# First input by single k tiles with products of ones ahead of it, constants replicated and loaded late, token rows among the idle transfers: a hybrid convolution and attention block on 8 cores of a Trainium2

## The chip, the cores and the metric

The kernel runs on the 8 cores of one Trainium2 chip. The cores exchange nothing; each writes its own rows of the output. The time is the device time of the slowest core, in microseconds (us). The engines are called TensorE (PE), VectorE (DVE), ScalarE (ACT), GpSimd (POOL) and SyncE (SP), which issues most of the DMA transfers.

## What is computed

One layer on x of 2048 tokens by 1024 channels, all in float32; cut to what matters:

```python
h = rmsnorm(x, norm_pre_g)
u_c, z_c, q, k, v, z_a, g = split_cols(h @ w_in)          # 1024, 512, 512, 512, 512, 512, 2048 columns
a, b = split(u_c); c = causal_depthwise_conv31(a * sigmoid(b)) + conv_b
y_c = (silu(layernorm(c)) * silu(z_c)) @ w_conv_proj
lam = exp(sum(lambda_q1 * lambda_k1)) - exp(sum(lambda_q2 * lambda_k2)) + 0.2
p = softmax(q1 @ k1.T * s + bias) - lam * softmax(q2 @ k2.T * s + bias)   # 4 heads, block-causal mask
y_a = (rmsnorm(p @ v, subln_g) * 0.8 * silu(z_a)) @ w_attn_proj
mixed = sigmoid(g[0]) * y_c + sigmoid(g[1]) * y_a
out = x + rmsnorm(mixed @ w_out, norm_post_g)
```

## The kernel before

Each core owns two tiles of 128 tokens, and with the 30 tokens ahead of each that the convolution needs (a halo) it works on 316 columns, `OWN_T`. Keys and values it computes for all 16 tiles (`x_cols`, 512 KB a tile, channels on partitions). A float32 product is made of three: both operands are split into a rounded part (`_hi`, ScalarE) and the rest (`_lo`, VectorE subtracts it), and TensorE multiplies hi with hi, lo with hi and hi with lo (`three`, L1692).

The weights of the own columns come in groups A_IN, Z_CONV, QUERY, Z_ATTN, GATE0 to GATE3 and CONV_OUT, each in four chunks of 512 KB. A chunk holds two of the eight k tiles (128 input channels each). They pass through a ring of five slots (`RING`): SyncE issues the load (L534) when TensorE has used the slot's last chunk (`wait_used`), ScalarE rounds it (`split_w`, L729), VectorE subtracts (`split_w`, L1139 in `subtract_high`), TensorE consumes. B_IN, KEY and VALUE have places of their own. Every engine has its program written out by hand, in order; nothing reorders it. Semaphores tie them.

**The start.** ScalarE issues the loads of the own columns (L812 to L816): `own_first` (the norm's gains and k tile 0), k tile 1, then three pairs. SyncE loads the first A_IN chunk in two halves (`load_first`, L517), the other three whole, then B_IN, the constants (`load_constants`, L524), Z_CONV, and x(0), keys, values. TensorE's first products are those of A_IN (L1724): for each pair of k tiles hi hi for both, lo hi for both, hi lo for both, four channel groups each, so 24 products of 316 columns a chunk. Then `sum_squares` (the squares of the own columns, summed by a product with ones), B's products group by group, with `spread_rstd` (the norms turned into a row for all partitions) after the second of four. ScalarE copies them to `rstd_cols` (L835), and VectorE's draining of A (`drain_a`) starts with that.

**The constants.** `small` (taps and convolution constants), `sub_gain` and `lambdas` are three transfers; `lambdas` and `sub_gain` are read once and broadcast to 128 partitions by the DMA. lambda is worked out by two reductions and seven small instructions on VectorE and two exponentials on ScalarE, right behind the splits of B.

**Token rows.** The norm of each of the 16 tiles comes from its rows: `load_rows(t)` (L561) brings 512 KB into one buffer, `rows_early`, for t under 8, and `measure(t)` (ScalarE, L746) squares and sums them. With one buffer `load_rows(t)` waits until tile t - 1 has been measured:

```python
            elif t < EARLY_ROWS:
                sp.wait_ge(ssq_ready, t)
```

SyncE waits there with all that is written behind it, the weight chunks too.

**The taps.** The depthwise convolution of 31 taps is on VectorE, four instructions a tap (`conv_taps`, L1208), written between the splits of the weights.

**The gates.** When a gate group's results are in `gate_piece`, `spill_gates` stores them to DRAM.

Of the kernel before, what the change touches and what calls it, by code (L numbers as in the profile page):

```python
# [7 lines left out]
ALU = mybir.AluOpType  # L8
# [3 lines left out]
P = 128  # L12
# [4 lines left out]
HEAD_DIM = 64  # L17
# [33 lines left out]
EARLY_ROWS = 8  # L51

# [69 lines left out]
def scores_of(s):  # L122
# [5 lines left out]
         (("rstd",), 7), (("b", 2), 6), (("b", 3), 7)]  # L128
# [124 lines left out]
def program(nc, ctx, dram):  # L253
# [12 lines left out]
    sub_gain = fixed("sub_gain", [P, P])  # L266
    small = fixed("small", [P, SMALL])
# [76 lines left out]
    lam_in = mem.at("lam_in", rx + 8 * KB, [P, 4, HEAD_DIM])  # L344
    lam_prod = mem.at("lam_prod", rx + 9 * KB, [P, 2, HEAD_DIM])
# [67 lines left out]
    drained = [sem(f"drained{b}") for b in range(BANKS)]  # L413
    const_loaded, const_set, masks_step = sem("const_loaded"), sem("const_set"), sem("masks_step")
    own_loaded = [sem(f"own_loaded{j}") for j in range(CHUNKS)]
    own_hi_ready, own_lo_ready = sem("own_hi_ready"), sem("own_lo_ready")
    squared_ready, summed_step = sem("squared_ready"), sem("summed_step")
    first_own_loaded, first_w_loaded, first_w_hi = sem("first_own_loaded"), sem("first_w_loaded"), sem("first_w_hi")
# [97 lines left out]
    def _(sp):  # L516
        def load_first():  # L517

            for k in range(2):
                part = slice(k * BANK, (k + 1) * BANK)  # L520
                sp.dma_start(w_raw[0][:, part], dram["w_early"][CHUNKS * A_IN, :, part])\
                    .then_inc((first_w_loaded, w_loaded[0])[k], 16)

        def load_constants():  # L524
            sp.dma_start(lam_in[:, :, :], dram["lambdas"].to_broadcast((P, 4, HEAD_DIM))).then_inc(const_loaded, 16)
            sp.dma_start(small[:, :], dram["small"]).then_inc(const_loaded, 16)
            sp.dma_start(sub_gain[:, :], dram["sub_gain"].to_broadcast((P, P))).then_inc(const_loaded, 16)
# [64 lines left out]
        load_first()  # L592
        for j in range(1, CHUNKS):
            load_stream(A_IN, (j,))
        for j in range(CHUNKS):
            load_b(j)
        load_constants()
# [24 lines left out]
        load_rows(6)  # L622
# [3 lines left out]
        load_rows(7)  # L626
# [77 lines left out]
    def _(act):  # L704
        def split_own(k):

            act.wait_ge(first_own_loaded if k == 0 else own_loaded[k // 2], 16)
            nc.scalar.activation(own_hi[:, k, :], own_raw[:, k, :], ACT.Copy, scale=norm_g[:, k:k + 1])\
                .then_inc(own_hi_ready, 1)
# [8 lines left out]
        def split_first(k):  # L718

            part = slice(k * BANK, (k + 1) * BANK)  # L720
            act.wait_ge((first_w_loaded, w_loaded[0])[k], 16)
            nc.scalar.copy(w_hi[0][:, part], w_raw[0][:, part]).then_inc((first_w_hi, w_hi_ready)[k], 1)
# [45 lines left out]
        def conv_swish():  # L768

            act.wait_ge(const_loaded, 16 * 3)  # L770
# [41 lines left out]
        act.dma_start(own_first, dram["own_first"]).then_inc(first_own_loaded, 16)  # L812
        act.dma_start(own_raw[:, 1, :], dram["own_cols"][:, 1, :]).then_inc(own_loaded[0], 16)
        for j in range(1, CHUNKS):
# [4 lines left out]
        for k in range(2):  # L819
            split_own(k)  # L820
            split_first(k)
        square_own(0)
# [1251 lines left out]
```

## Time and profile before

| | us |
|---|---|
| three runs, median (lowest to highest) | 413.55 (413.54 to 413.99) |
| the profiled execution, its own time | 414.09 |
| its span, first to last instruction, core 4 | 412.3 |
| spans of cores 0 to 7 | 410.0, 409.5, 410.9, 410.2, 412.3, 409.9, 409.7, 411.5 |
| granted TensorE clock of the cores | 0.996 to 0.998 |

The time is that of the slowest core, and 1.8 us of it lie beside the span. Spans count from each core's own first instruction. In a timeline a row is one instruction or some of one kind that follow each other (`x8`), with the start, the time from the first start to the last end, and in brackets the idle time ahead and what ended it. Matmuls overlap: the time between starts tells their pace better than the length of a row. A float32 product of 128 by 128 leaves two records, `x8` stands for four of them. Issues of DMA transfers are rows as well (SPq, ACTq); the transfer goes on after them.

### The profile page before, as it was taken

What the parts mean: (1) busy time and instruction counts of PE and PEld (TensorE: products, weight loads), DVE (VectorE), ACT (ScalarE), POOL (GpSimd) and SP (SyncE); (2) the same over time, 40 slices, a digit from 0 to 9 for tenths busy, and PEclk for the clock granted to TensorE, in tenths of its full rate; (3) what the DMA queues carried; (4) which work ended last, traced back from release to release, by engine and by line L of the source; (5) the groups of instructions that cost most, each with busy time, mean ns of one, the idle gap of its engine ahead of it and who ended that gap; (6) DMA issues with size and microseconds to landing.
All of it is one profiled execution on the core that took longest, in us unless ns stands there. A gap on an engine that the chain in (4) does not pass through costs nothing.

```text
span 412.3 us, 5344 instructions; the slowest of 8 cores (409.5 to 412.3 us)
## 1 busy us (share of the span) xinstructions
PE 394.5 (96%) x2007; PEld 333.2 (81%) x2007; DVE 280.3 (68%) x469; ACT 196.4 (48%) x298; POOL 59.6 (14%) x109
## 2 busy tenths in 40 slices
PE   1999999999999999999999999999999989998994
PEld 1999987888887888888888888888888779797783
DVE  1887977999999729837224162267468989988342
ACT  4857946717664563274044341022044986964120
POOL 0030203602011200300021010200110131322000
PEclk9999999999999999999999999999999999999998
DMA  7999944556798695100484402000110420692011
GB/s 182 309 285 325 349 133 147 209 147 179 273 284 252 243 299 186 53 0 0 105 303 156 172 7 103 6 19 2 51 52 3 163 91 0 205 295 95 21 51 51
DMA packets 18113, 59.85 MB, mean 145 GB/s; under 512 B 1948, under 2 KB 2600, under 8 KB 17960
## 3 DMA queue, kind: packets, MB, share of 16 engines
q1 hardware_dynamic: 17368, 58.21, 43.5%
q10 hardware_dynamic: 720, 1.30, 1.3%
q8 instruction: 16, 0.26, 0.3%
q14 instruction: 9, 0.07, 0.1%
HBM read 55.31 MB, written 4.20 MB: 144 GB/s over the span
## 4 chain that ended last, share of the span: by engine, by line
PE 82%; DVE 5%; issue 5%; ACT 4%; DMA 3%; POOL 1%; SPq 0%; DVEq 0%; POOLq 0%; ACTq 0%
PE banks L1695 54%; PE banks L1798 16%; PE banks L1724 4%; PE banks L1910 3%; PE banks L1768 3%; DVE scores L1311 2%; DMA conv_back<-conv_spill 2%; DMA own_all<-own_first 2%; PE banks L1930 1%; ACT scores L958 1%; DVE probs L1341 1%; DVE late_lo L1139 1%; ACT probs_t L968 1%; ACT late_hi L996 0%; POOL o_rstd L1103 0%
## 5 line engine op out<-in xcount | busy, mean ns | idle before, releaser
L1695 PE MATMUL banks<-kv_hi,x_parts 128*128 128x512 f32 x320 | 99.0, 390 | 0.0
L1695 PEld LDWEIGHTS banks<-kv_hi,x_parts 128*128 128x128 f32 x320 | 59.7, 188 | 12.2
L1695 PE MATMUL banks<-kv_lo,x_parts 128*128 128x512 f32 x160 | 62.3, 389 | 0.0
L1798 PE MATMUL banks<-x_parts,kv_hi 128*128 128x512 f32 x192 | 59.5, 391 | 0.0
L1220 DVE SCALAR_TENSOR_TENSOR conv_out<-conv_in,small,conv_out 128x256 f32<-128x256 f32 x120 | 49.0, 478 | 0.0
L1139 DVE TENSOR_TENSOR w_lo<-w_raw,w_hi 128x1024 fp32r<-128x1024 f32 x36 | 43.2, 1220 | 7.3 <-ACT w_hi L729 7.2
L729 ACT CAST w_hi<-w_raw 128x1024 fp32r<-128x1024 f32 x35 | 36.3, 1049 | 19.7 <-DMA w_raw<-w_early 19.4
L1798 PEld LDWEIGHTS banks<-x_parts,kv_hi 128*128 128x128 f32 x192 | 35.7, 188 | 7.5
L1695 PE MATMUL banks<-w_hi,own_hi 128*128 128x512 f32 x96 | 38.1, 397 | 0.0
L1695 PE MATMUL banks<-w_lo,own_hi 128*128 128x512 f32 x96 | 37.8, 394 | 0.0
L1695 PE MATMUL banks<-w_hi,own_lo 128*128 128x512 f32 x96 | 37.8, 394 | 0.0
L1798 PE MATMUL banks<-x_parts,kv_lo 128*128 128x512 f32 x96 | 37.4, 389 | 0.0
L1139 DVE TENSOR_TENSOR x_parts<-x_raw,x_parts 128x1024 fp32r<-128x1024 f32 x16 | 19.3, 1222 | 23.6 <-ACT x_parts L744 23.6
L1695 PEld LDWEIGHTS banks<-kv_lo,x_parts 128*128 128x128 f32 x160 | 30.0, 188 | 6.3
L802 ACT CAST keys<-k_rows 64x512 fp32r<-64x512 f32 x24 | 14.9, 619 | 36.4 <-DVE k_rows L1282 36.1
L1061 POOL TENSOR_SCALAR mean_sq<-ssq 128x1 f32<-128x1 f32 x16 | 9.7, 607 | 150.4 <-ACT rows_early L749 91.1
L1232 DVE TENSOR_SCALAR values<-banks,value_scale 128x512 f32<-128x512 f32 x16 | 12.0, 749 | 27.0 <-PE banks L1695 17.0
L958 ACT ACTIVATE scores<-scores,neg_max 128x1024 f32<-128x1024 f32 (+1 forms) x16 | 25.2, 1578 | 6.1 <-DVE neg_max L1320 6.1
L744 ACT CAST x_parts<-x_raw 128x1024 fp32r<-128x1024 f32 x16 | 16.8, 1049 | 21.9 <-DMA x_raw<-x_cols 21.9
L1910 PE MATMUL banks<-keys,q_parts 128*128 128x512 f32 x96 | 25.8, 406 | 0.3 <-DVE row_max L1311 0.2
L1291 DVE TENSOR_TENSOR keys<-k_rows,keys 64x512 fp32r<-64x512 f32 x24 | 16.5, 686 | 12.4 <-ACT keys L802 12.1
L1930 PE MATMUL banks<-values,probs_t 128*128 128x128 f32 x192 | 23.1, 275 | 0.0
(180 smaller groups left out, 715.6 us busy)
## 6 DMA issues: line engine op xcount, KB each, us to landing
w_raw<-w_early SPq DMA_DIRECT2D x35, 512.0 KB, 5.8
x_raw<-x_cols SPq DMA_DIRECT2D x16, 512.0 KB, 4.8
late_raw<-w_late SPq DMA_DIRECT2D x12, 512.0 KB, 4.8
kv_raw<-w_early SPq DMA_DIRECT2D x8, 512.0 KB, 15.0
rows_early<-x_rows SPq DMA_DIRECT2D x8, 512.0 KB, 6.1
rows_late<-x_rows SPq DMA_DIRECT2D x8, 512.0 KB, 6.2
b_raw<-w_early SPq DMA_DIRECT2D x4, 512.0 KB, 16.4
gate_spill<-gate_piece SPq DMA_DIRECT2D x4, 512.0 KB, 5.5
```

The costliest lines, as they stand in the source:

```text
L729: nc.scalar.copy(w_hi[slot][:, :], w_raw[slot][:, :]).then_inc(w_hi_ready, 1)
L744: nc.scalar.copy(x_high(t), x_raw[SLOT[t]][:, :, :]).then_inc(x_hi_ready, 1)
L802: nc.scalar.copy(keys[rows, h, m, group_columns(g)], k_rows[rows, n % 2, :]).then_inc(kt_hi_ready, 1)
L958: nc.scalar.activation(row, row, ACT.Exp, bias=neg_max[:, s % 2, m:m + 1], scale=slope(step_head(s)), accum_out=row_sum[:, s, m:m + 1]).th ...
L1139: nc.vector.tensor_tensor(out, raw, high.bitcast(F32), ALU.subtract).then_inc(signal, 1)
L1220: nc.vector.scalar_tensor_tensor(out=dst, in0=src, scalar=taps[:, c, tap:tap + 1], in1=dst, op0=ALU.mult, op1=ALU.add).then_inc(conv_step, 1)
L1291: done = nc.vector.tensor_tensor(keys[low, h, m, group_columns(g)], k_rows[high, n % 2, :], keys[high, h, m, group_columns(g)].bitcast(F32 ...
L1695: done = nc.tensor.matmul(out, a, w, start=first and part == 0, stop=last and part == 2)
L1724: done = nc.tensor.matmul(outs[c], wl if part == 2 else wh, own_lo[:, k, :] if part == 1 else own_hi[:, k, :], start=k == 0 and part == 0, ...
L1798: done = nc.tensor.matmul(out.rearrange("p (a b n) -> p a b n", a=2, b=2), w[:, k, cols], x, start=k == 0 and part == 0, stop=k == KD - 1 ...
L1910: done = nc.tensor.matmul(out[:, half * BANK:(half + 1) * BANK], q_parts[:, s % 2, m, part, :], keys[:, step_head(s), m, block * BANK:(blo ...
L1930: done = nc.tensor.matmul(out[:, 0:P], probs_t[s][:, k, :], values[:, k, step_head(s) * P:(step_head(s) + 1) * P], start=k == 0, stop=k == ...
```

## The change

- The own columns come as single k tiles: `own_first`, k tile 1, and after the table load and the first constant six more issues by ScalarE. All four A_IN chunks come in two halves (`load_halves`) and are rounded in halves (`split_half`). TensorE takes k tile by k tile: hi hi and lo hi of the first, of the second, then hi lo of both.
- Ahead of them TensorE makes 11 float32 products of ones by ones (128 x 128) in a free bank, as soon as ones are set.
- B's first two groups are made side by side, chunk by chunk; `sum_squares` stands ahead of the fourth chunk, `spread_rstd` in the middle of the third group. The squares of pairs 2 and 3 stand behind B's splits. One Z_CONV chunk is split ahead of the norms instead of two.
- `sub_gain` and `small` are one tensor, with `sub_gain` in 128 copies; `lambdas` too is replicated in DRAM. They are loaded behind the values' weights, and lambda is worked out after the convolution's first two taps.
- Rows 2 to 7 are loaded and measured sooner: rows(2) behind QUERY, rows(3), rows(4) behind Z_ATTN, rows(5) behind GATE0(0), rows(6) behind GATE0(1), rows(7) behind GATE1.
- A tap less stands ahead of GATE2, two less from the second chunk of GATE3 on; three come behind CONV_OUT(1).

```diff
+IDLE_PRODUCTS = 11
+FIRST_FREE = BANKS - 1
...
 SyncE
...
+        def load_halves(j):
+
+            for half in range(2):
+                part = slice(half * BANK, (half + 1) * BANK)
+                sp.dma_start(w_raw[j][:, part], dram["w_early"][CHUNKS * A_IN + j, :, part])\
+                    .then_inc((half_loaded[j], w_loaded[j])[half], 16)
...
         def load_constants():
...
+            sp.dma_start(small_all[:, :], dram["small"]).then_inc(const_loaded, 16)
+            wait_filled(sp, ("b", CT - 1))
+            sp.dma_start(lam_in[:, :, :].rearrange("p n d -> p (n d)"), dram["lambdas"]).then_inc(lam_loaded, 16)
...
             if t == 1:
 
                 wait_filled(sp, ("rstd",))
-                sp.wait_ge(lam_step, 2)
...
             load_kv(1, j)
+        load_constants()
         load_x(1)
         load_rows(1)
         load_stream(QUERY)
+        load_rows(2)
         load_x(2)
-        load_rows(2)
+        load_rows(3)
         load_stream(Z_ATTN)
+        load_rows(4)
         load_stream(GATE0, (0,))
+        load_rows(5)
         load_x(3)
-        load_rows(3)
-        load_stream(GATE0, (1, 2, 3))
+        load_stream(GATE0, (1,))
+        load_rows(6)
+        load_stream(GATE0, (2, 3))
         load_stream(GATE1)
-        load_rows(4)
+        load_rows(7)
         spill_gates(0)
         load_stream(GATE2)
-        load_rows(5)
         spill_gates(1)
...
 ScalarE
...
-        for j in range(1, CHUNKS):
-            part = slice(2 * j, 2 * j + 2)
-            act.dma_start(own_raw[:, part, :], dram["own_cols"][:, part, :]).then_inc(own_loaded[j], 16)
...
         act.wait_ge(const_set, 1)
         nc.scalar.activation(coef[:, 0, :], ones[:, 0:2], ACT.Copy)
+        for k in range(2, KD):
+            act.dma_start(own_raw[:, k, :], dram["own_cols"][:, k, :]).then_inc(own_loaded[k], 16)
...
+            for half in range(2):
+                split_own(2 * j + half)
+                split_half(j, half)
+            if j < 2:
+                square_own(j)
+        split_b(0)
+        split_b(1)
+        square_own(2)
+        split_b(2)
+        split_b(3)
+        square_own(3)
+        split_w(Z_CONV, (0,))
         wait_filled(act, ("rstd",))
...
-        split_w(Z_CONV, (2, 3))
+        split_w(Z_CONV, (1, 2, 3))
...
         nc.scalar.activation(z_conv[:, :, :], z_conv[:, :, :], ACT.Silu).then_inc(z_silu, 1)
+        act.wait_ge(lam_step, 2)
+        for j in range(2):
+            nc.scalar.activation(lam[:, 2 + j:3 + j], lam[:, j:j + 1], ACT.Exp).then_inc(lam_exp, 1)
         scale_keys(0)
...
         split_x(3)
+        measure(5)
         split_w(GATE0, (2,))
-        measure(3)
...
         split_w(GATE1, (2, 3))
-        measure(4)
+        measure(6)
...
 VectorE
...
-        conv_taps(18, 20)
+        conv_taps(18, 19)
         split_w(GATE2, (0,))
+        conv_taps(19, 20)
+        split_w(GATE2, (1,))
         conv_taps(20, 21)
-        split_w(GATE2, (1,))
-        conv_taps(21, 22)
         split_w(GATE2, (2,))
-        conv_taps(22, 24)
+        conv_taps(21, 23)
...
 TensorE
...
+        pe.wait_ge(const_set, 1)
+        for _ in range(IDLE_PRODUCTS):
+            nc.tensor.matmul(banks[:, FIRST_FREE, 0:P], ones[:, :], ones[:, :], start=True, stop=True)
+
...
+            for k, part in ((first, 0), (first, 1), (second, 0), (second, 1), (first, 2), (second, 2)):
...
+        for j in range(CHUNKS):
+            if j == CHUNKS - 1:
+                sum_squares()
+            for c in range(2):
+                second_input(c, outs[c], (2 * j, 2 * j + 1))
+        second_input(2, outs[2], range(KD // 2))
+        spread_rstd()
+        second_input(2, outs[2], range(KD // 2, KD))
+        second_input(3, claim(("b", 3))[:, 0:OWN_T], range(KD))
```

Where instructions stand now is shown at three places. The first is ScalarE between the last splits of VALUE and the first chunks of QUERY; `lam` holds lambda's terms. Before:

```order
L766 ACTIVATE b_rows<-b_rows 128x316
L854 ACT_TABLE_LOAD
L854 ACTIVATE z_conv<-z_conv 128x1024
L785 ACTIVATE k_rows<-banks,rstd 128x512
L729 CAST w_hi_106<-w_raw_116 128x1024
L729 CAST w_hi_107<-w_raw_117 128x1024
```

and now:

```order
L770 ACTIVATE b_rows<-b_rows 128x316
L753 ACTIVATE rows_early,ssq<-rows_early 128x1024
L856 ACT_TABLE_LOAD
L856 ACTIVATE z_conv<-z_conv 128x1024
L859 ACT_TABLE_LOAD
L859 ACTIVATE lam<-lam 128x1 x2
L789 ACTIVATE k_rows<-banks,rstd 128x512
L733 CAST w_hi_105<-w_raw_115 128x1024
L733 CAST w_hi_106<-w_raw_116 128x1024
```

A measurement stands ahead of Silu, and the two exponentials with a table load of their own stand ahead of the keys and the query chunks.

The second is SyncE from the last Z_ATTN chunk to the first of GATE2. `w_raw` are the ring's slots, `x_raw` holds x(3), `rows_early` the token rows, `gate_spill` the store of GATE0's results. Before:

```order
L534 DMA w_raw_114<-w_early 128x1024
L558 DMA x_raw_90<-x_cols 128x1024
L573 DMA rows_early<-x_rows 128x1024
L534 DMA w_raw_115<-w_early 128x1024
L534 DMA w_raw_116<-w_early 128x1024
L534 DMA w_raw_117<-w_early 128x1024
L534 DMA w_raw_113<-w_early 128x1024
L534 DMA w_raw_114<-w_early 128x1024
L534 DMA w_raw_115<-w_early 128x1024
L534 DMA w_raw_116<-w_early 128x1024
L573 DMA rows_early<-x_rows 128x1024
L590 DMA gate_spill<-gate_piece 128x1024
```

and now:

```order
L539 DMA w_raw_112<-w_early 128x1024
L577 DMA rows_early<-x_rows 128x1024
L539 DMA w_raw_113<-w_early 128x1024
L577 DMA rows_early<-x_rows 128x1024
L562 DMA x_raw_89<-x_cols 128x1024
L539 DMA w_raw_114<-w_early 128x1024
L577 DMA rows_early<-x_rows 128x1024
L539 DMA w_raw_115<-w_early 128x1024
L539 DMA w_raw_116<-w_early 128x1024
L539 DMA w_raw_112<-w_early 128x1024
L539 DMA w_raw_113<-w_early 128x1024
L539 DMA w_raw_114<-w_early 128x1024
```

The first row is GATE0(0) in the piece before and the last chunk of Z_ATTN in the piece after. Between Z_ATTN and GATE0(2) there stood one load of rows, and now there are three, the third right between GATE0(1), `w_raw_114`, and GATE0(2), `w_raw_115`. Behind the last row shown of now come GATE1(3), rows(7), the spill and GATE2.

The third is ScalarE in the same stretch, before:

```order
L729 CAST w_hi_105<-w_raw_115 128x1024
L744 CAST x_parts<-x_raw_90 128x1024
L729 CAST w_hi_106<-w_raw_116 128x1024
L749 ACTIVATE rows_early,ssq<-rows_early 128x1024
L755 ACTIVATE attn_gate<-banks,own_rstd 128x512 x2
L729 CAST w_hi_107<-w_raw_117 128x1024
L729 CAST w_hi_103<-w_raw_113 128x1024
L729 CAST w_hi_104<-w_raw_114 128x1024
```

and now:

```order
L733 CAST w_hi_104<-w_raw_114 128x1024
L748 CAST x_parts<-x_raw_89 128x1024
L753 ACTIVATE rows_early,ssq<-rows_early 128x1024
L733 CAST w_hi_105<-w_raw_115 128x1024
L759 ACT_TABLE_LOAD
L759 ACTIVATE attn_gate<-banks,own_rstd 128x512 x2
L733 CAST w_hi_106<-w_raw_116 128x1024
L733 CAST w_hi_102<-w_raw_112 128x1024
```

The measurement (L749, now L753) stood behind the rounding of GATE0(2) and stands ahead of it now.

## Rows read from the trace of the kernel before

**Rows 1.** The page's head, then its part 1, busy time and share of the span.

```profile
span 412.3 us, 5344 instructions; the slowest of 8 cores (409.5 to 412.3 us)
PE 394.5 (96%) x2007; PEld 333.2 (81%) x2007; DVE 280.3 (68%) x469; ACT 196.4 (48%) x298; POOL 59.6 (14%) x109
```

**Rows 2.** TensorE's timeline on core 4, first products: start us, length us, what, idle before.

```profile
8.66 2.51 PE L1724 MATMUL banks<-own_hi,w_hi 128*128 128x316 f32 x8 [8.66 <-ACT w_hi L722]
10.96 2.31 PE L1724 MATMUL banks<-own_lo,w_hi 128*128 128x316 f32 x8
13.07 1.46 PE L1724 MATMUL banks<-own_hi,w_lo 128*128 128x316 f32 x8
14.37 1.33 PE L1724 MATMUL banks<-own_hi,w_hi 128*128 128x316 f32 x8
15.53 1.33 PE L1724 MATMUL banks<-own_lo,w_hi 128*128 128x316 f32 x8
```

**Rows 3.** TensorE's timeline on core 4, where four chunks begin.

```profile
63.11 0.48 PE L1695 MATMUL banks<-w_hi,own_hi 128*128 128x512 f32 x1
88.72 0.40 PE L1695 MATMUL banks<-w_hi,own_hi 128*128 128x512 f32 x1
102.62 0.39 PE L1695 MATMUL banks<-w_hi,own_hi 128*128 128x512 f32 x1
108.20 0.39 PE L1695 MATMUL banks<-w_hi,own_hi 128*128 128x512 f32 x1
```

**Rows 4.** One stretch of core 4; engines busy, then granted clock, DMA share, GB/s.

```profile
8.70:13.30 4.60, 4.60 (x17) 4.51 (x18) 3.14 (x5) 3.46 (x7) 0.00 (x0) 1.00 1.00 316
```

**Rows 5.** TensorE's timeline on core 4, eight records of four fp32 products.

```profile
330.51 1.11 PE L1768 MATMUL banks<-ident,probs 128*128 128x128 f32 x8 [0.59 <-ACT probs_t L968]
```

**Rows 6.** ScalarE's timeline on core 4, start of the program.

```profile
1.65 1.69 ACTq L816 DMA_DIRECT2D own_all<-own_cols  x3
7.45 0.56 ACT L708 ACTIVATE own_hi<-own_all 128x316 fp32r<-128x316 f32 x1 [2.57 <-DMA own_all<-own_first]
```

**Rows 7.** VectorE's timeline on core 4.

```profile
34.00 1.67 DVE L1183 TENSOR_TENSOR conv_in<-banks,rstd_cols 128x316 f32<-128x316 f32 x4 [2.28 <-ACT rstd_cols L835]
54.09 1.37 DVE L1215 TENSOR_SCALAR conv_out<-conv_in,small 128x256 f32<-128x256 f32 x4
59.17 2.36 DVE L1139 TENSOR_TENSOR w_lo<-w_raw,w_hi 128x1024 fp32r<-128x1024 f32 x2 [2.11 <-ACT w_hi L729]
```

**Rows 8.** ScalarE's timeline on core 4, the table load for Silu and the keys.

```profile
54.28 1.28 ACT L854 ACT_TABLE_LOAD   x1 [3.59 <-DVE z_conv L1204]
57.51 0.69 ACT L785 ACTIVATE k_rows<-banks,rstd 128x512 f32<-128x512 f32 x1 [0.88 <-PE banks L1695]
```

**Rows 9.** SyncE's timeline on core 4, issues of weight chunks.

```profile
88.91 0.33 SPq L534 DMA_DIRECT2D w_raw<-w_early  x1
91.69 0.33 SPq L534 DMA_DIRECT2D w_raw<-w_early  x1
109.53 0.43 SPq L534 DMA_DIRECT2D w_raw<-w_early  x1
```

**Rows 10.** ScalarE's timeline on core 4; a DMA behind the arrow landed at the start.

```profile
93.72 1.05 ACT L729 CAST w_hi<-w_raw 128x1024 fp32r<-128x1024 f32 x1 [6.39 <-DMA w_raw<-w_early]
96.33 1.05 ACT L729 CAST w_hi<-w_raw 128x1024 fp32r<-128x1024 f32 x1 [0.62 <-DMA w_raw<-w_early]
97.28 1.06 ACT L749 ACTIVATE rows_early<-rows_early 128x1024 f32<-128x1024 f32 x1
111.30 1.05 ACT L729 CAST w_hi<-w_raw 128x1024 fp32r<-128x1024 f32 x1 [1.28 <-DMA w_raw<-w_early]
115.04 1.06 ACT L729 CAST w_hi<-w_raw 128x1024 fp32r<-128x1024 f32 x1 [1.34 <-DMA w_raw<-w_early]
```

**Rows 11.** VectorE's timeline on core 4, eight instructions of two taps.

```profile
99.93 3.25 DVE L1220 SCALAR_TENSOR_TENSOR conv_out<-conv_in,small,conv_out 128x256 f32<-128x256 f32 x8
```

**Rows 12.** DMA issues on core 0, 60 to 112 us: count, KB, median us to landing.

```profile
w_raw<-w_early SPq DMA_DIRECT2D x14, 512.0 KB, 4.2
```

More of the change, by code:

```diff
@@ L265, in program @@
     ones = fixed("ones", [P, P])
-    sub_gain = fixed("sub_gain", [P, P])
-    small = fixed("small", [P, SMALL])
+    small_all = fixed("small_all", [P, P + SMALL])
+    sub_gain, small = small_all[:, 0:P], small_all[:, P:P + SMALL]
     taps = small[:, 0:CT * TAPS].rearrange("p (c t) -> p c t", c=CT)
@@ L716, in square_own, with split_half @@
                 .then_inc(squared_ready, 1)
[L718 to L722, printed above, removed]
+        def split_half(j, half):
+            part = slice(half * BANK, (half + 1) * BANK)
+            act.wait_ge((half_loaded[j], w_loaded[j])[half], 16)
+            nc.scalar.copy(w_hi[j][:, part], w_raw[j][:, part]).then_inc((half_hi_ready, w_hi_ready)[half], 1)
         def split_w(group, chunks=range(CHUNKS)):
@@ L1435, in _ @@
             split_w(A_IN, (j,))
-            add_squares(j)
-        for j in range(CHUNKS):
-            split_b(j)
-        dve.wait_ge(const_loaded, 16 * 3)
-        for j in range(2):
-            nc.vector.tensor_tensor_reduce(out=lam_prod[:, j, :], in0=lam_in[:, 2 * j, :], in1=lam_in[:, 2 * j + 1, :],
-                                           scale=1.0, scalar=0.0, op0=ALU.mult, op1=ALU.add,
-                                           accum_out=lam[:, j:j + 1]).then_inc(lam_step, 1)
+            if j < 2:
+                add_squares(j)
+        split_b(0)
+        split_b(1)
+        add_squares(2)
+        split_b(2)
+        split_b(3)
+        add_squares(3)
         wait_filled(dve, ("ssq",))
@@ new lines, in _ @@
+            first, second = 2 * j, 2 * j + 1
+            for k, part in ((first, 0), (first, 1), (second, 0), (second, 1), (first, 2), (second, 2)):
+                if part == 0:
+                    pe.wait_ge(own_hi_ready, k + 1)
+                    pe.wait_ge((half_hi_ready, w_hi_ready)[k % 2], j + 1)
+                elif part == 1:
+                    pe.wait_ge(own_lo_ready, k + 1)
+                else:
+                    wait_w(A_IN, j)
+                for c in range(CT):
+                    wh, wl = channels(ring_slot(stream_at(A_IN, j)), k, c)
+                    last = k == KD - 1 and part == 2
+                    done = nc.tensor.matmul(outs[c], wl if part == 2 else wh,
+                                            own_lo[:, k, :] if part == 1 else own_hi[:, k, :],
+                                            start=k == 0 and part == 0, stop=last)
+                    if last:
+                        fills(done, ("a", c))
@@ L1751, in spread_rstd, with second_input @@
             fills(done, ("rstd",))
-        sum_squares()
-        for c in range(CT):
-            out = claim(("b", c))
-            for k in range(KD):
+        def second_input(c, out, k_tiles):
+            for k in k_tiles:
                 pe.wait_ge(b_lo_ready, k // 2 + 1)
                 cols = slice((k % 2) * BANK + c * P, (k % 2) * BANK + (c + 1) * P)
-                done = three(out[:, 0:OWN_T], b_hi[k // 2][:, cols], b_lo[k // 2][:, cols],
-                             own_hi[:, k, :], own_lo[:, k, :], k == 0, k == KD - 1)
-            fills(done, ("b", c))
-            if c == 1:
-                spread_rstd()
+                done = three(out, b_hi[k // 2][:, cols], b_lo[k // 2][:, cols], own_hi[:, k, :], own_lo[:, k, :],
+                             k == 0, k == KD - 1)
+            if k_tiles[-1] == KD - 1:
+                fills(done, ("b", c))
+        outs = [claim(("b", c))[:, 0:OWN_T] for c in range(CT - 1)]
+        for j in range(CHUNKS):
+            if j == CHUNKS - 1:
[6 more added lines that the diff above has]
+        second_input(3, claim(("b", 3))[:, 0:OWN_T], range(KD))
         def turn(job, sources, width=P):
@@ L2058 @@
             "own_first": np.ascontiguousarray(np.concatenate([columns(norm_pre_g), own_cols[:, 0, :]], axis=1)),
-            "small": np.ascontiguousarray(np.concatenate([taps, columns(conv_b), columns(conv_ln_g),
+            "small": np.ascontiguousarray(np.concatenate([np.broadcast_to(subln_g, (P, P)), taps, columns(conv_b), columns(conv_ln_g),
                                                           columns(conv_ln_b), position], axis=1)),
```

136 lines of the change are left out of this document (48 added, 88 removed).

## Prediction

> **What bounds the kernel now.** I read the spans of the cores first: the cores span 409.5 to 412.3 us, and core 4, whose page this is, ends last [rows 1]. Its chain sets the time; the core that ends first has 2.8 us of room. Then the busy times: TensorE works 394.5 of 412.3 us [rows 1]. 8.7 of the 17.8 us that are left lie ahead of its first product [rows 2]: the kernel is bound by TensorE, and only what makes TensorE start sooner, run faster or wait counts. Then I went through its timeline, to see which stages have room. In the first 5.7 us it is slow: 24 products from 8.66 to 14.37, where eight at full pace take 1.16 us, so 24 take 3.48 [rows 2]. In the stage of queries and gates each 512 KB chunk of weights gives TensorE 2.78 us of work (seven chunks from 88.72 to 108.20 [rows 3]), and the reader is to see there how little ahead of it the chunks are: a transfer takes 4.6 to 5.5 us, then ScalarE's rounding and VectorE's subtraction follow, and the ring lets SyncE issue it only when TensorE has left the slot.
>
> The sum is made in the profiled execution (414.1 us, 0.5 over the median of 413.55) as a change against it, and is then laid on the median.
>
> **1. The start: clock and order of the first products, -2.2 us.** From 10.96 to 13.07 eight products of 316 columns start 0.264 us apart, from 14.37 to 15.53 0.145 us [rows 2]: that is the 1.2 GHz level and then the 2.4 GHz level, after an engine that had done nothing for 8.66 us. The granted clock of the stretch stands at 1.00 [rows 4], so it is the spacing that shows the level. The time lost is 5.71 - 3.48 = 2.23 us. Eleven fp32 products of ones now run ahead. Four such products (eight records) take 1.11 us at full level [rows 5], so 0.28 each, at half level 0.56 at most: 11 take 3.1 to 6.1 us. They begin at about 1 us, when ones is set, and end by 7.1, ahead of the first real product. That start itself stays: the first input part lands at 7.4 [rows 6], its issue is still ScalarE's first instruction. The other transfers are now six issues of 0.56 us (three took 1.69 [rows 6]), behind a table load of 1.28 and the constant: 1 + 1.3 + 0.2 + 6 x 0.56 = 5.9, or 6.6 from where the table load ends later; both hidden under the 7.4. Halves for the other three chunks and the order hi, lo per k tile cost TensorE nothing: the same products, and after 14.37 it runs at full pace already. Bounds for the part: -2.8 (start 0.6 earlier, by a first part that doesn't share the queue) and +0.6.
>
> A rule that bears on it: the Trainium skill (TensorE: Matmul & The Clock Gate, Part 1) says that the array is throttled by default and after an idle window. The stop between the ones and the first real product is the place where it would bite; it is the first rival below.
>
> **2. Products of B by chunk, squares and the spread of the norms later, 0.** The same number of products; the norms come 12 products later (12 x 0.145 = 1.75 us), so VectorE's chain of conv inputs starts at 34.00 - 2.2 + 1.75 = 33.5 instead of 34.00 [rows 7], with one Z split (1.2) more behind it. Taps 0 and 1 then start at 54.1 - 0.5 + 1.2 = 54.8 [rows 7] and end at about 58, two taps being some 3.2 [rows 11].
>
> **3. Lambda late, +0.7 us, and -0.2.** ScalarE's chain there: table and Silu (1.28 [rows 8], and 1.05 as any pass over 128x1024 [rows 10]) from 54.9 to 57.3, then the table for Exp again 1.28; two exponentials (an estimate from such rows: 0.3 together), the keys 0.6 (a row of 0.69 that overlaps the next [rows 8]), the first query chunk 1.05: 60.5. VectorE's subtraction (two took 2.36 [rows 7]) ends at 61.6. TensorE wants it at 63.11 - 2.2 = 60.9 [rows 3]: 0.7 us of wait. The two later waits there vanish, -0.2. Bounds: 0 (the exponentials wait for nothing and the key projection is late too) and 2.5 (the table twice). The later table load for Silu lies behind a wait that is longer.
>
> **4. Token rows 3 to 6 sooner, +3.1 us.** Here the change puts a wait on SyncE ahead of weights. Rows(6) may only go when ScalarE has measured rows(5), and that now stands behind the splits of GATE0(1) and of x(3); GATE0(2) is issued only behind rows(6). Let a = 88.72, where TensorE begins the second Z_ATTN chunk [rows 3]. GATE0(1) is issued at a + 0.2 [rows 9], lands at a + 5.0; split and x(3)'s split end at a + 7.0, the measurement (1.06 + the read) at a + 8.1 [rows 10]. Then rows(6) and GATE0(2) go at a + 8.6; before it was a + 3.0 [rows 9]. It took 4.6 to land [rows 9, 10], so a + 13.2; rounding a + 14.2, subtraction a + 15.4. TensorE wants the chunk at 102.62 = a + 13.9 [rows 3]: a wait of 1.5. Then VectorE does its two taps (3.2 [rows 11]) and the next split (1.2), so GATE0(3) is ready at a + 19.8, wanted at a + 16.7. Total lag 3.1. The room was 2.6 and 1.1 us; it is used up. Bounds: the median landing of core 0 in this stretch is 4.2 us [rows 12], two transfers in a row sooner by 0.6 and 0.4, so 2.1; 5.5 as at 109.53 [rows 9, 10] for both gives 3.1 + 0.7 + 0.9 = 4.7.
>
> **5. Rows(7) ahead of GATE2, +4.2 us.** The same knot again: rows(7) waits for the measurement of rows(6), behind the split of GATE1(3). With P = 108.20 [rows 3]: GATE1(3) lands at 111.30 [rows 10], split and measurement end at P + 5.3; rows(7), the spill and GATE2(0) are issued by P + 6.1, before at P + 1.3 [rows 9]. 5.5 us to land (109.53 to 115.04 [rows 9, 10]): P + 11.6, ready at P + 13.9, wanted at P + 4 x 2.78 = P + 11.1. A wait of 2.8. GATE2(1) and (2) come with one tap between, 1.6 + 1.2 = 2.8 us, just TensorE's pace; ahead of GATE2(3) stand two taps (3.2 + 1.2 = 4.4 against 2.8), so another 1.4 (as the room is nil). Bounds: landing in 4.2, and GATE1(3) by as much sooner, gives 4.2 - 1.3 - 0.4 = 2.5; the page's median of later chunks 5.8 gives 4.5; 5.2 with both drawn out.
>
> **6. What is gone behind that, -0.4 us.** Rows(5) to (7) no longer stand in the last gate groups and one or two taps move behind CONV_OUT; that saves the small waits there of some 0.2, and as TensorE comes later by 7 us its loads have more time: 0.2 again. Constants in 128 copies: a few hundred KB more in a queue that is not full there: nothing. Bound: -1.6.
>
> Sum: -2.2 + 0.7 - 0.2 + 3.1 + 4.2 - 0.4 = **+5.2 us**: 419.3 for an execution as the profiled one, **418.8** by the median. By its own bounds (-2.8 to 0.6, -0.2 to 2.3, 2.1 to 4.7, 2.5 to 5.2, -1.6 to 0), not all at one end, 415.8 to 421.6.
>
> **The rivals.**
>
> A. The clock has fallen back. The products of ones end at 4 to 7 us, the first real one is at 8.66 [rows 2]: a stop of 2 to 4 us. For it: the engine began at the half level after its stop at the start, and the run has no stop as long in mid-course that shows otherwise. The skill's rule above says the same in kind. Against: only that the stop is a third of the 8.66 us that came before the slow products; I give it 0.17, since nothing here shows a stop of this length. Then the 2.2 us are not won: 418.8 + 2.2 = 421.0.
> B. Faster, the other side: SyncE's new waits cost nothing, as the transfers land sooner. The point where it decides is the landing time: with 3.2 us each instead of 4.6 and 5.0, GATE0(3) is ready at a + 16.7, as wanted; GATE2 needs 4.2 less in its two together, some 3.4 each instead of 5.5. Then only -2.2 + 0.7 - 0.2 - 0.2 = -1.9: 411.7. For it: SyncE's queue holds fewer transfers at that point, so they don't share. Against: the lowest median of the eight cores in the stretch is 4.2 [rows 12].
> C. ScalarE's six issues reach past 7.4 us. An issue took 0.56 us [rows 6]; at 1.0 each they end at about 8.6 and the first split starts 1.2 later, TensorE with it, up to 2.7 if each later tile is late too: 420 to 421.5.
> That the change doesn't do what it says can be left out: the new order is in the instructions, and only the clock could fail it, which is A.
>
> **How the numbers follow.** Main case 0.62 (415.8 to 421.6); A 0.17, slower as well; C 0.07; B 0.14, faster. No change would need waits between these, of about 2 us against 7: 0.04, taken from the main case and B. So faster 0.14, the same (within 0.2%, 0.8 us, about what a measurement of this kernel can tell) 0.04, slower 0.82. The range is 414.8 to 421.6: the main case with a little more at its lower end, where shorter landings lead, and A's middle; B and the far ends of A and C are left out.
>
> **What would show it.** In the profile after: the first 24 real products 0.145 us apart from 8.7 us on (if 0.264: A); ScalarE's first split at 7.4 (if later: C); VectorE's subtraction for the first query chunk at 61.6; GATE0(2) issued 5.6 us later against TensorE's place than before; TensorE waits of 1.5 for GATE0(2) and GATE0(3) each, 2.8 for GATE2(0) and 1.4 for GATE2(3), named by the subtraction (w_lo). If TensorE's row of waits shows no w_lo at all, steps 4 and 5 are wrong and the kernel is faster.

## The result and the profile after

The changed kernel takes 420.41 us (median of 4 runs, 419.31 to 420.98) against 413.73 of the kernel before beside it: a ratio of 1.016 (95% interval 1.0143 to 1.0176), 6.7 us slower. The forecast was 418.8, its range 414.8 to 421.6. In some executions the cores of one die ran at a lower clock and took longer; the ratios here and below leave these out.

The profiled execution took 419.31 us. The spans first, as [rows 1]; the columns are the span and the mean granted TensorE clock:

```profile
core 0: 417.5 us, clock 0.989
...
core 3: 412.1 us, clock 0.999
core 4: 417.1 us, clock 0.989
core 5: 412.9 us, clock 0.994
...
```

The cores fall in two groups, 412 to 413 and 417. In each pair (0 and 1, 2 and 3, and so on) one core is late. It is the one whose first input lands late (here 0, 2, 4 and 7), and which of the two it is changes from run to run. I read on in core 4, a late one as before. TensorE's waits on it (line waited for, us in total, times, longest):

```profile
PE banks L1704 <- DVE w_lo L1142: 5.1, 4, 2.6
PE banks L1733 <- ACT w_hi L726: 3.1, 1, 3.1
```

The weights' subtraction (`w_lo`) now stands in this list with four waits. Before, it did not on core 4. Their places, in TensorE's timeline, and three rows without a wait:

```profile
63.32 0.47 PE L1704 MATMUL banks<-w_hi,own_hi 128*128 128x512 f32 x1 [0.70 <-DVE w_lo L1142]
...
88.66 0.40 PE L1704 MATMUL banks<-w_hi,own_hi 128*128 128x512 f32 x1
...
103.24 0.50 PE L1704 MATMUL banks<-w_hi,own_hi 128*128 128x512 f32 x1 [0.52 <-DVE w_lo L1142]
107.54 0.50 PE L1704 MATMUL banks<-w_hi,own_hi 128*128 128x512 f32 x1 [1.25 <-DVE w_lo L1142]
110.42 0.40 PE L1704 MATMUL banks<-w_hi,own_hi 128*128 128x512 f32 x1
...
124.33 0.62 PE L1704 MATMUL banks<-w_hi,own_hi 128*128 128x512 f32 x1 [2.60 <-DVE w_lo L1142]
...
128.75 0.39 PE L1704 MATMUL banks<-w_hi,own_hi 128*128 128x512 f32 x1
```

The four with brackets are the first chunk of QUERY, GATE0(2), GATE0(3) and GATE2(0). The rows at 88.66 and 110.42 are the places that the prediction calls a and P; the last row is GATE2(1). The brackets count idle time up to the modelled end of the product before; from start to start, against the usual step, the four are 0.9, 0.7, 1.4 and 2.8 us. GATE2(1) comes 4.42 us after GATE2(0), where a chunk lasts 2.78: 1.6 us are lost with no wait at all. The next view says why.

**The clock.** Two stretches at the start and two around GATE2(0) on core 4, as [rows 4]; the third number from the right is the granted clock:

```profile
6.00:9.00 3.00, 0.32 (x1) 0.35 (x2) 0.55 (x1) 1.50 (x3) 0.00 (x0) 0.91 1.00 237
9.00:12.00 3.00, 3.00 (x13) 3.00 (x13) 2.59 (x4) 2.72 (x6) 0.00 (x0) 0.52 1.00 351
...
121.00:124.30 3.30, 0.72 (x4) 0.24 (x3) 1.35 (x2) 2.25 (x3) 0.00 (x0) 1.00 1.02 418
124.30:128.00 3.70, 3.67 (x9) 2.92 (x10) 3.70 (x8) 3.70 (x5) 0.00 (x0) 0.54 0.63 226
```

Up to the end of the gates the clock stood at its half level, 1.2 GHz, twice on this core, and both times behind a stop: 3.1 us between the products of ones and the first real one, and 2.6 us ahead of GATE2(0). TensorE's timeline at the start, as [rows 2], core 4:

```profile
0.98 4.64 PE L1717 MATMUL banks<-ones 128*128 128x128 f32 x22 [0.98 <-POOL summed L1042]
8.68 1.39 PE L1733 MATMUL banks<-own_hi,w_hi 128*128 128x316 f32 x4 [3.06 <-ACT w_hi L726]
9.87 1.26 PE L1733 MATMUL banks<-own_lo,w_hi 128*128 128x316 f32 x4
10.93 1.16 PE L1733 MATMUL banks<-own_hi,w_hi 128*128 128x316 f32 x4
```

and core 5, whose input landed at 5.3 instead of 7.5:

```profile
6.52 0.81 PE L1733 MATMUL banks<-own_hi,w_hi 128*128 128x316 f32 x4 [0.73 <-ACT w_hi L726]
7.17 0.74 PE L1733 MATMUL banks<-own_lo,w_hi 128*128 128x316 f32 x4
```

The ones end at 5.6. On core 5 the next product comes 0.7 us later and runs at full pace, the next group of four 0.65 us behind it (6.52 to 7.17). On core 4 it comes 3.1 us later, and the groups start 1.06 us apart (9.87 to 10.93).

**SyncE's waits.** Its issues, as [rows 9]: rows(6) and GATE0(2); rows(7) and GATE2(0), on core 4. Then ScalarE's rounding of GATE0(2) and of GATE2(0), which start at the landing, as [rows 10].

```profile
95.23 0.33 SPq L577 DMA_DIRECT2D rows_early<-x_rows  x1
95.60 0.91 SPq L539 DMA_DIRECT2D w_raw<-w_early  x2
...
114.27 0.33 SPq L577 DMA_DIRECT2D rows_early<-x_rows  x1
...
115.12 2.97 SPq L539 DMA_DIRECT2D w_raw<-w_early  x3
```

```profile
95.01 0.19 ACT L753 ACTIVATION_READ_ACCUMULATOR rows_early<-rows_early 128x1 f32 x1
100.88 1.05 ACT L733 CAST w_hi<-w_raw 128x1024 fp32r<-128x1024 f32 x1 [5.67 <-DMA w_raw<-w_early]
...
121.88 1.04 ACT L733 CAST w_hi<-w_raw 128x1024 fp32r<-128x1024 f32 x1 [7.64 <-DMA w_raw<-w_early]
```

The measurement of rows(5) ends at 95.2 and rows(6) goes in the same moment, with GATE0(2) right behind it. GATE0(2) is issued at a + 6.9 (a = 88.66 here); before, it was a + 3.0.

### The profile page after: what moved, and what is told of

Its sections match the earlier page's. It is cut to its first block, busy times and chain, and to the rows that moved or that the text cites. A ratio compares the mean times of both kernels' runs of the same rounds, so it can differ in the third digit from the quotient of the medians.

```text
span 417.5 us, 5399 instructions; the slowest of 8 cores (412.1 to 417.5 us)
## 1 busy us (share of the span) xinstructions
PE 400.2 (96%) x2029; PEld 338.3 (81%) x2029; DVE 280.4 (67%) x469; ACT 198.4 (48%) x303; POOL 65.9 (16%) x109
## 4 chain that ended last, share of the span: by engine, by line
PE 70%; DVE 10%; DMA 7%; ACT 6%; issue 4%; POOL 1%; SPq 1%; DVEq 0%; POOLq 0%; ACTq 0%
PE banks L1704 42%; PE banks L1816 16%; PE banks L1733 4%; DMA w_raw<-w_early 4%; PE banks L1928 3%; PE banks L1786 3%; DVE kv_lo L1176 2%; PE banks L1948 2%; DVE w_lo L1142 2%; DVE scores L1314 2%; DMA own_all<-own_first 2%; DMA conv_back<-conv_spill 2%; ACT w_hi L733 1%; ACT scores L962 1%; DVE conv_out L1223 1%
## 5 line engine op out<-in xcount | busy, mean ns | idle before, releaser
L1223 DVE SCALAR_TENSOR_TENSOR conv_out<-conv_in,small_all,conv_out 128x256 f32<-128x256 f32 x120 | 49.0, 477 | 0.0
L733 ACT CAST w_hi<-w_raw 128x1024 fp32r<-128x1024 f32 x32 | 32.5, 1048 | 23.4 <-DMA w_raw<-w_early 23.3
L1064 POOL TENSOR_SCALAR mean_sq<-ssq 128x1 f32<-128x1 f32 x16 | 13.7, 854 | 101.6 <-ACT rows_late L753 59.2
L1704 PEld LDWEIGHTS banks<-w_hi,own_hi 128*128 128x128 f32 x96 | 18.4, 192 | 10.9 <-issue 4.0
L1294 DVE TENSOR_TENSOR keys<-k_rows,keys 64x512 fp32r<-64x512 f32 x24 | 16.5, 687 | 12.4 <-ACT keys L806 12.2
```

The source lines that it names most:

```text
L733: nc.scalar.copy(w_hi[slot][:, :], w_raw[slot][:, :]).then_inc(w_hi_ready, 1)
L1064: nc.gpsimd.tensor_scalar(mean_sq[:, t:t + 1], ssq[:, t:t + 1], 1.0 / D_MODEL, EPS, ALU.mult, ALU.add)\
L1223: nc.vector.scalar_tensor_tensor(out=dst, in0=src, scalar=taps[:, c, tap:tap + 1], in1=dst, op0=ALU.mult, op1=ALU.add).then_inc(conv_step, 1)
L1294: done = nc.vector.tensor_tensor(keys[low, h, m, group_columns(g)], k_rows[high, n % 2, :], keys[high, h, m, group_columns(g)].bitcast(F32 ...
L1704: done = nc.tensor.matmul(out, a, w, start=first and part == 0, stop=last and part == 2)
```

## The experiments

All ratios are to the kernel before, timed beside it on the same chip; in brackets the 95% interval. None of the kernels leaves out any of the computation. The kernels were timed on several chips, and the changed kernel itself stood at 1.016 on one and 1.0138 on another: a difference of 0.2% between ratios from two chips is not one that time alone can show.

### One row load behind its weights, then the other, then both

The first moves rows(6), the second rows(7), the third makes both edits.

```diff
-        load_rows(6)
         load_stream(GATE0, (2, 3))
+        load_rows(6)
```

> The changed kernel with one load moved: rows(6) is issued behind GATE0(3) instead of ahead of GATE0(2). The changed kernel stands at 420.4 (1.016 of before). Theory, SyncE's wait: TensorE's waits of 0.7 ahead of GATE0(2) and 1.4 ahead of GATE0(3) go, 2.1 us, so 418.3; GATE0(2) is issued within 3.5 us of GATE0(1) instead of 6.7. Rival, VectorE's pace: VectorE is busy without a break there, so its splits come no sooner and only the 0.7 goes: 419.7. Rival, the same wait moves on: rows(6), now ahead of GATE1(0), holds GATE1 by what GATE0(2) gains: 420.4.

Measured: 418.69 us, 1.0087 (1.0071 to 1.0103), by the two ratios some 3.0 us under the changed kernel. TensorE's work from 86 to 110 us on core 4 of this kernel and of the changed one, in this order (busy time stands second):

```profile
86.00:110.00 24.00, 24.00 (x107) 19.56 (x106) 23.89 (x42) 13.98 (x17) 3.84 (x4) 1.00 0.62 197
```

```profile
86.00:110.00 24.00, 22.23 (x96) 17.43 (x95) 20.70 (x36) 12.61 (x15) 3.33 (x4) 1.00 0.57 197
```

No wait is left in this stretch. VectorE, which is the third number, was busy for 20.70 us of it in the changed kernel and is for 23.89 now: it had been waiting for the weights too. So the wait was SyncE's, and both rivals fall: VectorE's splits do come sooner, and GATE1 does not wait. The size is 0.9 us more than the theory's 2.1; that is open. The wait ahead of GATE2(0) stayed. On cores 1 and 4 (3.1 and 2.9 us) the half level followed it; on core 2, behind 2.6 us, the clock stayed up, and there the two taps ahead of GATE2(3) show. Its granted clock from 121 to 125 us, and its two waits:

```profile
121.00:125.00 4.00, 3.11 (x14) 2.57 (x15) 4.00 (x8) 4.00 (x6) 0.00 (x0) 1.00 0.66 260
```

```profile
121.89 0.47 PE L1704 MATMUL banks<-w_hi,own_hi 128*128 128x512 f32 x1 [2.62 <-DVE w_lo L1142]
...
131.54 0.50 PE L1704 MATMUL banks<-w_hi,own_hi 128*128 128x512 f32 x1 [1.06 <-DVE w_lo L1142]
```

```diff
-        load_rows(7)
         spill_gates(0)
         load_stream(GATE2)
+        load_rows(7)
...
         split_w(GATE2, (2, 3))
-        measure(7)
         split_w(GATE3, (0, 1))
         gates_out(2)
 
         split_w(GATE3, (2, 3))
+        measure(7)
```

> The changed kernel with rows(7) issued behind GATE2 instead of ahead of it, and measured behind the split of GATE3(3). Theory, SyncE's wait and the clock that it costs: the wait of 2.8 ahead of GATE2(0) goes, and with it the stretch at the half level behind it (1.6 us), 4.4 in all: 416.0; the granted clock stays 1.00 from 86 to 150 us. Rival, the two taps ahead of GATE2(3) and not the clock make the second part: it stays, 1.4 us of wait there, and 417.4 comes out.

Measured: 417.74 us, 1.0064 (1.0036 to 1.0091), some 4.0 us under the changed kernel. No core waits at GATE2 at all, so both the wait and what followed it are gone. The rival's wait of 1.4 did not come, but theory and rival are not apart by this on every core: where the clock fell the second part is its 1.6 us, where it stayed it is the taps' 1.2, as the run before shows. On core 6, the slowest, it is GATE0(2) that now waits 3.3 us (the longest in its row of waits), and this stop too brings the half level (0.91 from 86 to 110 us), so the clock did not stay at 1.00 there as expected.

> Both loads moved, rows(6) behind GATE0(3) and rows(7) behind GATE2. Theory: both waits go, the sum of the two: 420.4 - 2.1 - 4.4 = 413.9, the same as before within 0.3. What is left of the change is the start (-0.7 on the cores that start late) and lambda (+0.9). Rival, they share a resource (VectorE's backlog): less than the sum, 415 or more.

Measured: 414.25 us, 0.9979 (0.9957 to 1.0001), and on another chip, as `rows67_again`, 414.52, 0.9983 (0.9963 to 1.0004). The two gains add up (1.016 - 0.0073 - 0.0096 = 0.999), and the rival falls. Without these two placings nothing that the time can show is left of the cost; lambda's wait of 0.7 us is still there in these traces, set against what the start gives.

> Rows(6) and rows(7) behind, 11 ones, again, as the measure for the next run on the same chip: 0.998 of before within 0.003.

### The products of ones

```diff
-IDLE_PRODUCTS = 11
+IDLE_PRODUCTS = 0
```

> The changed kernel without the products of ones. Theory: on the cores that start late (8.7 us) the clock had fallen back in the stop of 3.1 us, and the ones bring only the 0.7 us by which its stretch at the half level is shorter: +0.7, 421.1; on the cores that start early (6.5) they bring 2.2 or more, which does not set the time unless one of them is then the last: at 413 + 2.2 it is not. Rival, the ones bring nothing to the end, since the waits at the two row loads take up whatever the start gives: 420.4. Rival, the ones hold up the first products on the early cores, and without them these begin at 6.0: no effect on the time either, but seen in the trace.

Measured: 424.24 us, 1.0203 (1.0165 to 1.0241). The theory's 421.1 is 1.018 of before and lies in this interval, the first rival's 1.016 just outside. The last rival falls: the early cores' products begin at 6.5 to 7.1 us, with ones at 6.2 to 6.6. Stage A (TensorE's products of A_IN) took 15.5 to 16.5 us on the four late cores, with ones 15.3 to 15.5. The changed kernel was timed again on another chip, to see whether the chip makes the difference:

> The changed kernel as it is, timed on the same chip as the next three, as their measure: 1.016 of before within 0.003, as on the first chip. If it comes out at 1.020, as the kernel without ones did on another chip, that kernel's +0.4% over the changed one is the chip's and not the ones'.

421.4 us, 1.0138 (1.0111 to 1.0165): it does not come out at 1.020. And the ones were taken from the kernel with both row loads behind, where no later wait hides them:

> The run before without products of ones. Without the waits of the two row loads nothing behind the start can hide what the ones bring. Theory: to the late cores, which set the time, 11 ones bring nothing or up to 0.7 us, since the clock is back at the half level when their first product comes; so 0.998 to 1.000 of before, and stage A on late cores 15.4 to 16 us in both kernels; on the early cores stage A takes 16 instead of 14 and they end 2 us later, at 410, still not last. Rival, the +0.4% of the kernel without ones on the first chip was real: 1.002.

413.66 us, 0.9952 (0.993 to 0.9974), beside 0.9983 with 11 ones on the same chip: without them it is faster if anything, also than the theory's 0.998 to 1.000, and the rival's 1.002 falls. At last the first of them once more:

> The changed kernel without ones, again. The first time it stood at 1.020 of before, the changed kernel at 1.016 and 1.014 on two other chips, yet with rows(6) and rows(7) behind the kernel without ones was the faster by 0.3%. Theory, the ones bring the late cores nothing, and the first figure was that chip's: 1.014 to 1.016 now. Rival, in this kernel the ones do help, by 0.4% or more, as the waits at the row loads are longer without them: 1.020 again.

1.0178 (1.007 to 1.0286): the interval holds theory and rival, and nothing follows from it alone. By stage A 11 ones bring the late cores 0.5 us on average in the changed kernel and 0.1 with both row loads behind (15.4 to 16.6 with them, 15.4 to 16.3 without). Why the kernel without them was 0.3% faster in one place and 0.4% slower in another stays open. The rival of the last run has something for it: without ones the late cores wait 1.1 to 2.0 us ahead of GATE0(2), in the changed kernel 0.5 to 1.0. But in `after_again`, with ones, cores 5 and 7 wait 2.0 and 2.6 us, so it is not shown. Here are TensorE's first products without ones, on the late core 7, and with 11, on core 4 of `rows67_again`:

```profile
8.74 1.39 PE L1733 MATMUL banks<-own_hi,w_hi 128*128 128x316 f32 x4 [8.74 <-ACT w_hi L726]
9.93 1.25 PE L1733 MATMUL banks<-own_lo,w_hi 128*128 128x316 f32 x4
```

```profile
9.07 1.39 PE L1733 MATMUL banks<-own_hi,w_hi 128*128 128x316 f32 x4 [3.71 <-ACT w_hi L726]
10.26 1.25 PE L1733 MATMUL banks<-own_lo,w_hi 128*128 128x316 f32 x4
```

The pace is the same, 1.19 us from the first four to the next in both, 0.66 on the core with 24 ones below, which keeps its clock: after a stop of 3.7 us these first products are no faster than without ones.

The stop is not all. On an early core of `after_again`, core 6, the ones took 5.06 us (4.64 on core 4 of the changed kernel), and the products began at the half pace behind a stop of only 0.9 us:

```profile
0.98 5.06 PE L1717 MATMUL banks<-ones 128*128 128x128 f32 x22 [0.98 <-POOL summed L1042]
6.96 1.39 PE L1733 MATMUL banks<-own_hi,w_hi 128*128 128x316 f32 x4 [0.91 <-ACT w_hi L726]
8.15 1.25 PE L1733 MATMUL banks<-own_lo,w_hi 128*128 128x316 f32 x4
```

The recorded clock reads 1.00 throughout there, as at the start of the kernel before, so it had not come up yet. Core 1 of `rows67_again` shows the same behind 1.0 us, and so does the late core 0 of `after_again` behind 3.0. Eleven ones can be too few as well as too early.

More of them last longer and shorten the stop:

```diff
-IDLE_PRODUCTS = 11
+IDLE_PRODUCTS = 24
```

> Rows(6) and rows(7) behind, as in the run before that stood at 0.998 of before, and 24 products of ones instead of 11. At the half level nine of them take 3.9 us, at the full one 15 take 3.3: they end at about 8.2, 0.5 to 1 us ahead of the first real product of the late cores instead of 3.1 us. Theory, the clock fell back in that stop: now it stays, stage A takes 14.0 us on late cores as on the early ones instead of 15.4 to 16, so -1.4 to -2, 0.994 of before. The early cores start at 8.3 instead of 6.5 and end 1.8 later, at about 409.5, not last. Rival, the half level on late cores has nothing to do with the stop (contention of the pair's transfers feeds them late): stage A stays at 15.4, 0.998.

Measured: 413.18 us, 0.9934 (0.9907 to 0.996). Core 0:

```profile
0.98 7.90 PE L1717 MATMUL banks<-ones 128*128 128x128 f32 x48 [0.98 <-POOL summed L1042]
8.63 0.82 PE L1733 MATMUL banks<-own_hi,w_hi 128*128 128x316 f32 x4
9.29 0.74 PE L1733 MATMUL banks<-own_lo,w_hi 128*128 128x316 f32 x4
```

Full pace from the first product on, on all eight cores. Stage A took 14.1 us here and 14.0 to 14.2 on six others, the spans lie between 408.7 and 411.6, and the two groups of cores are gone. The rival falls: late cores can run at full pace. The 24 ones change two things at once, how long they last and how long the stop is. On core 4 of the changed kernel the record shows the clock falling behind the ones, so there it was the stop; how much each did on the other cores was not taken apart.

The kernel before with the same 24 and nothing else:

> The kernel before with nothing but 24 products of ones ahead of its first product. Theory: its 2.2 us at the half level on the late cores go, and nothing else changes at the start: 411.5 or 0.995 of before. Rival, the ring stage gives some of it back, as it does on the early cores of the kernel before (their lead of 2.7 us at the end of A was 1.2 at the end of the gates): 0.997.

Measured: 414.91 us, 0.9989 (0.9963 to 1.0015). The theory's 0.995 lies outside the interval; the rival's 0.997 lies in it, but the trace shows another reason, at the start. The clock does stay up, but, on core 0:

```profile
11.42 1.31 PE L1728 MATMUL banks<-own_hi,w_lo 128*128 128x316 f32 x8
13.81 1.42 PE L1728 MATMUL banks<-own_hi,w_hi 128*128 128x316 f32 x8 [1.07 <-ACT w_hi L729]
```

At full pace TensorE is through with the first chunk before the second, loaded and rounded as a whole, is there (1.1 us of wait), and stage A takes 15.6 us. Its late cores end stage A at 23.9 to 24.3 us, the kernel before at 23.9 to 25.1, `rows67_ones24` at 22.7 to 23.8. With single k tiles and halves seven of the eight cores had no such wait (core 5 had one of 0.9). So the ones pay at the start where the input comes in small pieces; the times alone, 0.1% here against 0.5% there on different chips, would not show it.

### Lambda

```diff
         measure(1)
+        act.wait_ge(lam_step, 2)
+        for j in range(2):
+            nc.scalar.activation(lam[:, 2 + j:3 + j], lam[:, j:j + 1], ACT.Exp).then_inc(lam_exp, 1)
 
         for c in range(CT):
             wait_drained(act, ("zc", c))
         nc.scalar.activation(z_conv[:, :, :], z_conv[:, :, :], ACT.Silu).then_inc(z_silu, 1)
-        act.wait_ge(lam_step, 2)
-        for j in range(2):
-            nc.scalar.activation(lam[:, 2 + j:3 + j], lam[:, j:j + 1], ACT.Exp).then_inc(lam_exp, 1)
```

On VectorE the two reductions move ahead of the draining of Z_CONV likewise.

> Rows(6) and rows(7) behind, 11 ones, and lambda's reductions ahead of the draining of Z_CONV, its exponentials ahead of Silu, in ScalarE's idle 2.4 us there. Theory, ScalarE's second table load stands in the chain to the first query chunk: the wait of 0.87 us goes, -0.9, 0.996 of before. Rival, VectorE's chain is as late (its taps end at 59.1, then nine small instructions and the split): less than half of it goes, 0.997 to 0.998.

Measured: 413.39 us, 0.9954 (0.9936 to 0.9973), against 0.998 without this edit on two other chips. The gain of 0.3% is hardly larger than what two chips differ by, so it is the trace that has to show it. ScalarE in the changed kernel behind Silu, core 4:

```profile
58.82 1.28 ACT L859 ACT_TABLE_LOAD   x1
60.11 0.29 ACT L859 ACTIVATE lam<-lam 128x1 f32<-128x1 f32 x2
60.31 0.67 ACT L789 ACTIVATE k_rows<-banks,rstd 128x512 f32<-128x512 f32 x1
```

and in this one, core 0:

```profile
52.20 0.30 ACT L855 ACTIVATE lam<-lam 128x1 f32<-128x1 f32 x2
53.43 1.28 ACT L859 ACT_TABLE_LOAD   x1 [0.93 <-DVE z_conv L1207]
54.73 1.06 ACT L859 ACTIVATE z_conv<-z_conv 128x1024 f32<-128x1024 f32 x1
55.70 0.67 ACT L789 ACTIVATE k_rows<-banks,rstd 128x512 f32<-128x512 f32 x1
```

The two table loads are still two, but the first fills idle time, and the keys follow Silu. The wait ahead of the first query chunk is gone on all eight cores, and the rival falls. The edit relieves VectorE too: two of its nine small instructions move ahead, and the seven others no longer wait for the exponentials.

> All three. Theory: the gains add up, -1.4 to -2 and -0.9 on top of 0.998: 0.992 of before, 410.4. Rival, the early cores, which start 1.8 later now, become the last ones, or the ring stage gives back what the start gains: 0.995.

Measured: 412.56 us, 0.9919 (0.989 to 0.9947). The gains add up, and the rival's 0.995 lies just outside. This is the fastest version, 3.4 us under the kernel before and 9 to 10 under the changed one.

## Why the prediction held, and where a step missed

The direction came out by the mechanism that was forecast, and so did most of the size: the two row loads were to cost 7.3 us and cost 6.6. The term for the clock at the start failed, and a named rival took its place. That the total is only 1.6 us off is in part luck, as the errors of the other terms, -0.9 and three times +0.2, nearly cancel. The sums run on core 4 to the end of the gates, the first product behind them, before and now:

```profile
141.74 0.62 PE L1695 MATMUL banks<-kv_hi,x_parts 128*128 128x512 f32 x2
```

```profile
148.22 0.63 PE L1704 MATMUL banks<-kv_hi,x_parts 128*128 128x512 f32 x2
```

- **Step 1, the clock, -2.2.** It failed on the four late cores. Core 4 gained 0.7 (its products of A end at 24.1, before at 24.8); the late cores as a group end them at 23.9 to 24.4, before at 23.9 to 25.1. The early ones gained 2.1 to 2.6 (stage A 14.0 to 14.2 us, before 16.1 to 16.6). Rival A came true where it counts, and it had 0.17. The argument against it, that this stop is shorter than the 8.7 us ahead of the slow products, said nothing about a stop of this length. The Trainium skill's rule (TensorE: Matmul & The Clock Gate, Part 1) is that the array is throttled again after an idle window. Core 4's two stops agree with it, 3.1 and 2.6 us with 0.52 and 0.54 behind them; behind 2.2 us on core 3 of the same run the clock stayed up. With rival A in the sum it would have been 421.0, and 420.4 was measured. That halves and the order per k tile bring nothing was also wrong: at full pace they save up to 1.1 us of wait, as the kernel before with 24 ones shows.
- **Step 2** was mis-sized: the taps start at 56.3, not 54.8. Only step 3 hung on it.
- **Step 3, lambda, +0.7.** Measured 0.9, at 63.3, by ScalarE's chain as forecast: the rounding begins at 60.9. VectorE's nine small instructions, which I had not counted, end at 61.8. Seven of them wait for ScalarE's exponentials, so this chain too hangs on the second table load.
- **Step 4, +3.1.** 2.2 (from GATE0(3)'s 107.54 - 88.66 = 18.9, before 16.7). GATE0(1) landed 3.3 us after its issue and not 4.8, GATE0(2) 5.3 and not 4.6. The chain was right, so GATE0(2) went at a + 6.9 and not a + 8.6; the landings were taken from single rows, and the step's lower bound, 2.1, was nearly reached.
- **Step 5, +4.2.** 4.4. The wait of 2.8 came to the tenth, and that is luck: GATE2(0) was issued at P + 4.7 and not P + 6.1 (P = 110.42), but took 6.8 us to land and not 5.5, so that it was there at P + 11.5, forecast P + 11.6. Its second part holds a slip, too: 4.4 less 2.8 is 1.6, not 1.4. On core 4 that part did not come: in place of the two taps' 1.4 stands the clock behind the stop (1.6), in which VectorE caught up. Where the clock stayed up, as on core 2 of `rows6_behind`, the taps' wait is there, 1.1 in the brackets and 1.2 from start to start.
- **Step 6, -0.4.** -0.2 up to the end of the gates. There the sum stood at +6.5, forecast +5.2. Of the 1.3 more, 1.5 are from the clock at the start and 0.2 each from steps 3, 5 and 6, less 0.9 from step 4; that leaves 0.1.
- **Behind the gates** core 4 gained 1.7 us back; 0.8 of it is a wait for `mixed` that took 1.4 us before and 0.6 now, the rest is open. Core 0 gained next to nothing there (its span is 7.5 longer in all). The profiled run moved by 5.2 us and the median by 6.7. The profiled execution is the fastest of the four of the changed kernel (419.31 us); what the others lost more is not shown.
- **Rival B** fell: the median landings of the cores from 60 to 112 us were 4.6 to 5.7 us, before 4.2 to 5.2, so not shorter. **Rival C** fell: the six issues ended at 6.0, 1.5 us ahead of the first split.

## What to carry to other kernels

A wait on a queue is paid by everything behind it. A load that could come late must not stand ahead of one that can't, if it waits for another engine's work that is itself held up by a late transfer. Here moving two such loads by a few places was worth some 7 us of 420.

Work that only keeps a clock up has to be long enough to bring it up, and has to last until the real work begins on the core where it begins last: here 24 products that ended at most 0.7 us ahead did it, 11 that ended 3 us ahead did not. Count the stops that a change makes, not only the waits: a stop of 2.6 us could cost 1.6 more behind it.

Where cores differ in when they start, measure a gain at the start on the late ones.

## What the runs showed of the hardware

- The length of a stop alone does not tell whether the clock falls. Of TensorE's stops at the start and around the gates, in the traces of all these kernels, none between 0.8 and 1.96 us was followed by a fall of the granted clock, and each of 2.83 us or more was, where the clock had been up. Of 37 between 1.97 and 2.79 us 26 were and 11 were not: 2.60 us on core 4 of the changed kernel brought 0.54, 2.08 on core 3 of `rows6_behind` 0.77 and 0.67 in the 3 us before and after 121, and 2.62 on its core 2 nothing.
- The fall can come behind the stop, when TensorE works again: on core 2 of the changed kernel the first two groups came 0.65 us apart behind a stop of 2.3 us, and the level fell 1.5 us after the first product (0.90 from 9 to 10 us, 0.50 from 10 to 11).
- At the start of the program the record reads 1.00 while the spacing of the products is that of 1.2 GHz ([rows 2, 4]); once the level has changed in the run, the record shows it, 0.52 with the same spacing. On core 6 of `after_again` it reads 1.00 while groups of four start 1.19 us apart behind the ones.
- Of each pair of cores one has its first input at 5.3 us and the other at 7.5 (5.0 to 6.0 and 7.1 to 8.2 over all runs of the changed kernel and its variants), and which one it is changes between runs.
